# A gated delta rule with beta in the decay's exponent, the inverse applied after the state product, and the next head's key root moved ahead

**Profiler page.** One profiled execution on the slowest core, in us unless ns is written; L12 is line 12 of the kernel. 1 busy time (PEld: TensorE's weight loads), 2 busy tenths in 40 slices (PEclk: granted clock), 3 DMA queues, 4 the chain that ended last, 5 costly groups with the idle time before them and its releaser, 6 DMA issues.

```text
span 1450.0 us, 24344 instructions
## 1 busy us (share of the span) xinstructions
PE 1419.7 (98%) x9400; PEld 1147.2 (79%) x9400; DVE 556.5 (38%) x1058; ACT 577.1 (40%) x987; POOL 550.8 (38%) x268
## 2 busy tenths in 40 slices
PE   5999999999999999999999999999999999999998
PEld 5977777777777888888888887778788888888887
DVE  3555666666644222220122225774322221022210
ACT  5654445545535242232223334875334232223221
POOL 2542333232322444344434444122345344434432
PEclk9999999999999999999999999999999999999999
DMA  6331111111110423233232243111233323422232
GB/s 234 122 112 60 60 60 45 59 44 46 52 56 25 124 95 105 89 90 109 97 106 78 80 125 95 45 49 45 77 109 102 102 69 102 135 87 88 76 93 78
DMA packets 39230, 124.15 MB, mean 86 GB/s; under 512 B 4192, under 2 KB 5472, under 8 KB 39136
## 3 DMA queue, kind: packets, MB, share of 16 engines
q1 hardware_dynamic: 38976, 122.55, 26.6%
q10 hardware_dynamic: 160, 0.26, 0.1%
HBM read 120.44 MB, written 2.10 MB: 85 GB/s over the span
## 4 chain that ended last, share of the span: by engine, by line
PE 93%; DVE 3%; ACT 2%; issue 1%; DMA 0%; DVEq 0%; SPq 0%; ACTq 0%
PE bank L623 79%; PE bank L953 1%; ACT ws L1256 1%; PE bank L824 1%; PE bank L981 1%; DVE ws L1723 1%; DVE ws L1720 1%; DVE act_lo L1720 1%; PE bank L801 1%; PE bank L1188 1%; PE bank L635 1%; PE bank L1212 1%; PE bank L870 1%; PE bank L1199 1%; PE bank L970 0%
## 5 line engine op out<-in xcount | busy, mean ns | idle before, releaser
L563 POOL TENSOR_TENSOR w_lo<-w_raw,w_hi 128x1024 fp32r<-128x1024 f32 (+1 forms) x248 | 529.8, 2152 | 770.5 <-ACT w_hi L1256 770.5
L623 PE MATMUL bank<-act_hi,w_hi 128*128 128x512 f32 (+1 forms) x1776 | 709.1, 399 | 3.9 <-DVE act_lo L1720 2.6
L623 PE MATMUL bank<-act_hi,w_lo 128*128 128x512 f32 (+1 forms) x1776 | 680.5, 383 | 0.0
L623 PE MATMUL bank<-act_lo,w_hi 128*128 128x512 f32 (+1 forms) x1776 | 679.8, 383 | 0.0
L623 PEld LDWEIGHTS bank<-act_hi,w_hi 128*128 128x128 f32 x1776 | 335.4, 189 | 71.3 <-issue 4.6
L623 PEld LDWEIGHTS bank<-act_hi,w_lo 128*128 128x128 f32 x1776 | 335.0, 189 | 65.6
L623 PEld LDWEIGHTS bank<-act_lo,w_hi 128*128 128x128 f32 x1776 | 335.8, 189 | 58.5 <-issue 2.9
L1256 ACT ACTIVATE w_hi<-w_raw 128x1024 fp32r<-128x1024 f32 (+1 forms) x248 | 228.7, 952 | 92.7 <-PE bank L623 90.6
L1714 DVE TENSOR_TENSOR ws<-bank,ws 128x512 f32<-128x512 f32 x110 | 75.9, 691 | 333.9 <-PE bank L623 323.7
L1256 ACT ACTIVATE ws<-ws 128x512 f32<-128x512 f32 (+2 forms) x120 | 79.7, 665 | 157.9 <-DVE ws L1714 111.8
L2062 DVE TENSOR_TENSOR xT<-xT,bank 128x512 f32<-128x512 f32 (+1 forms) x48 | 33.0, 687 | 258.2 <-PE bank L623 258.2
(11 more groups left out here) (178 smaller groups left out, 957.9 us busy)
## 6 DMA issues: line engine op xcount, KB each, us to landing
w_raw<-w_stream SPq DMA_DIRECT2D x154, 512.0 KB, 3.3
w_raw<-w_out SPq DMA_DIRECT2D x32, 384.0 KB, 3.2
w_raw<-w_down SPq DMA_DIRECT2D x32, 384.0 KB, 3.1
w_raw<-w_down SPq DMA_DIRECT2D x32, 320.0 KB, 3.1
ws<-x_in SPq DMA_DIRECT2D x1, 2048.0 KB, 8.5
ws<-mem_in SPq DMA_DIRECT2D x2, 512.0 KB, 4.8
out<-ws SPq DMA_DIRECT2D x1, 1024.0 KB, 4.2
out<-ws SPq DMA_DIRECT2D x1, 768.0 KB, 3.6
```

The costliest lines, as they stand in the source:

```text
L563: nc.gpsimd.tensor_tensor(w_lo[:, s, 0:width * P], w_raw[:, s, 0:width * P], w_hi[:, s, 0:width * P].bitcast(F32), ALU.subtract).then_inc( ...
L623: mm = nc.tensor.matmul(acc, wt[:, c % RING, wsl], at[:, act0(k0 + k), off:off + n], start=(start and k == 0 and m == 0), stop=(stop and k ...
```

**Starting point.**

| | before |
|---|---|
| median of 3 runs | 1452.02 us (1448.91 to 1452.94) |
| the profiled execution's own time | 1451.81 us |
| its span in the profile | 1450.0 us |
| TensorE busy (matmuls) | 1419.7 us, 98% |
| VectorE busy | 556.5 us, 38% |
| ScalarE busy | 577.1 us, 40% |
| GpSimd busy | 550.8 us, 38% |
| chain that ended last, by engine | PE 93%, DVE 3%, ACT 2%, issue 1% |
| mean granted TensorE clock | 0.999 of full speed |

**Computes.**

```python
g = jnp.cumsum(g, axis=-1)                      # within a chunk
decay = jnp.exp(jnp.where(tril, g[..., :, None] - g[..., None, :], -jnp.inf))
k_beta = k * beta[..., None]
v_beta = v * beta[..., None]
m = jnp.where(strict, jnp.einsum('bhncd,bhnsd->bhncs', k_beta, k) * decay, 0.0)
t_inv = lax.linalg.triangular_solve(eye + m, eye, left_side=True, lower=True, unit_diagonal=True)
u = t_inv @ v_beta
w = t_inv @ (k_beta * jnp.exp(g)[..., None])
attn_intra = jnp.where(tril, jnp.einsum('bhncd,bhnsd->bhncs', q, k) * decay, 0.0)
...
def step(state, inp):
    qd, kd, u_c, w_c, a_c, gl = inp
    v_new = u_c - jnp.einsum('bhcd,bhde->bhce', w_c, state)
    o = jnp.einsum('bhcd,bhde->bhce', qd, state) + jnp.einsum('bhcs,bhse->bhce', a_c, v_new)
    state = state * gl[..., None, None] + jnp.einsum('bhcd,bhce->bhde', kd, v_new)
    return state, o
```

**Change tried.** Beta is no longer a factor of rows: its logarithm is added to the exponent of the decay, so that the matrix of decayed key products has beta on the other side, and the query products take it along. The row of betas, and its broadcast by a second gate product, are gone. In the scan the kernel before formed the product of inverse and keys for all chunks ahead of the scan; now each chunk forms keys times state, subtracts it from the values on VectorE, and multiplies by the inverse. GpSimd makes the keys for it, from the normed keys and the row of decays. The pieces of filler, the key sums and the value transposes in the scan have other places, and the next head's key root (ScalarE) and normed keys (VectorE) stand ahead of the output's square and sum. The preparation of the gates at the start of the delta rule is rewritten to go with it (mostly left out here).

```diff
...
-        def pick(h, half):
-            return act_hi[P // 2 * half:P // 2 * (half + 1), 16:18, :].rearrange("p a c -> p (a c)")[:, h * P:(h + 1) * P]
-        def rows(half):
-            return act_hi[P // 2 * half:P // 2 * (half + 1), 18, :]
+        def pick(h):
+            return act_hi[0:HB, 16:18, :].rearrange("p a c -> p (a c)")[:, h * P:(h + 1) * P]
+        gate_rows = act_hi[0:HB, 18, :]
...
+                pool.wait_ge(S.kn_done, h + 1)
+                if due(h):
+                    pool.wait_ge(S.x_mm, (NT - 1) * h)
+                nc.gpsimd.tensor_tensor(w(KBG), w(KN), w(EG), ALU.mult).then_inc(S.kbg_done, 1)
...
-                for half in range(2):
-                    nc.tensor.matmul(psum(D[2 + half]), pick(h, half), rows(half), start=True, stop=True
-                                     ).then_inc(S.gb_done, 1)
+                nc.tensor.matmul(psum(D[2]), pick(h), gate_rows, start=True, stop=True).then_inc(S.gb_done, 1)
...
-                pe.wait_ge(S.kb_done, h + 1)
                 for t in range(NT):
-                    mm = nc.tensor.matmul(bank[:, D[1], t * P:(t + 1) * P], tt(KN, t), tt(PM, t), start=True, stop=True)
+                    mm = nc.tensor.matmul(bank[:, D[1], t * P:(t + 1) * P], tt(KN, t), tt(KN, t), start=True, stop=True)
...
                 for t in range(NT):
-                    mm = nc.tensor.matmul(bank[:, D[2], t * P:(t + 1) * P], tt(KBG, t), tt(ZZ, t), start=True, stop=True)
-                mm.then_inc(S.nw_mm, 1)
-                for t in range(NT):
                     n = NT * h + t
                     if due(n):
                         pe.wait_ge(S.v_done, n)
-                    v_acc = bank[:, D[3], 0:P]
-                    mm = nc.tensor.matmul(v_acc, tt(ZZ, t), tt(VB, t), start=True, stop=(t == 0))
                     if t:
-                        if t < NT - 1:
-                            fill(23 + 2 * t, 24 + 2 * t)
-                        elif h + 1 < DN_HEADS:
-                            key_sums_dn(h + 1)
-                        pe.wait_ge(S.nw_done, h + 1)
                         pe.wait_ge(S.s_done, 3 * h + t)
-                        mm = nc.tensor.matmul(v_acc, tt(MM, t), state[:], start=False, stop=True)
-                    mm.then_inc(S.v_mm, 1)
+                        nc.tensor.matmul(bank[:, D[2], 0:P], tt(KBG, t), state[:], start=True, stop=True
+                                         ).then_inc(S.x_mm, 1)
+                        fill(*((26, 27), (29, 30), (31, 32))[t - 1])
+                        pe.wait_ge(S.x_done, 3 * h + t)
+                    nc.tensor.matmul(bank[:, D[3], 0:P], tt(ZZ, t), tt(VB, t), start=True, stop=True
+                                     ).then_inc(S.v_mm, 1)
                     o_acc = bank[:, D[5], t * P:(t + 1) * P]
                     pe.wait_ge(S.qd_done, h + 1)
                     if t:
                         nc.tensor.matmul(o_acc, state[:], tt(EG, t), start=True, stop=False)
-                    fill(min(24 + 2 * t, 29), min(25 + 2 * t, 30))
+                    if t < NT - 1:
+                        fill(24 + 3 * t, 25 + 3 * t)
+                    elif h + 1 < DN_HEADS:
+                        value_transposes(h + 1)
                     pe.wait_ge(S.v_done, n + 1)
                     if t < NT - 1:
                                          start=True, stop=True).then_inc(S.s_mm, 1)
                     pe.wait_ge(S.at_done, h + 1)
                     mm = nc.tensor.matmul(o_acc, ws[:, E0, t * P:(t + 1) * P], tt(AT, t), start=(t == 0), stop=True)
+                    if t < NT - 2:
+                        fill(25 + 3 * t, 26 + 3 * t)
+                    elif t == NT - 2 and h + 1 < DN_HEADS:
+                        key_sums_dn(h + 1)
                 mm.then_inc(S.o_done, 1)
-                fill(30, 32)
-                if h + 1 < DN_HEADS:
-                    value_transposes(h + 1)
...
                 act.preload_act_table_set("natural_log_exp_and_others")
+                if following:
+                    rr_k(h + 1)
                 act.wait_ge(S.o_done, h + 1)
                 if not following:
                     a(w(E1), psum(D[5]), ACT.Square).then_inc(S.osq, 1)
                     return
                 a(psum(D[0]), psum(D[5]), ACT.Square).then_inc(S.osq, 1)
-                rr_k(h + 1)
...
+            V.tensor_scalar(dn(LNB), ba_ps[:, 0:DN_HEADS, :], -1.0, None, ALU.mult).then_inc(S.ba_dve, 1)
...
+            stt(dn_s[:, NG, :], bank[:, D[1], 0:32], -1.0, dn_s[:, LNB, :], ALU.mult, ALU.subtract).then_inc(S.ba_dve, 1)
...
-                dve.wait_ge(S.gb_done, 2 * h + 2)
-                dve.wait_ge(S.kn_done, h + 1)
-                mul(w(PM), w(KN), psum(D[3])).then_inc(S.kb_done, 1)
                 dve.wait_ge(S.eg_done, h + 1)
                 V.tensor_tensor(w4(DD), psum4(D[2]), over_tiles(NEG_LOWER), ALU.add).then_inc(S.dm_pre, 1)
                 if due(h):
                     split_o(h - 1)
                 dve.wait_ge(S.vtr_done, h + 1)
-                mul(w4(VB), psum4(D[4]), dn_bcast(BETA, h)).then_inc(S.vb_done, 1)
+                cp(w(VB), psum(D[4])).then_inc(S.vb_done, 1)
                 dve.wait_ge(S.dm_done, NT * h + NT)
                 dve.wait_ge(S.gg_done, 2 * h + 1)
                 mul(psum(D[1]), psum(D[1]), w(DD)).then_inc(S.mt_done, 1)
                 if due(h):
                     o_finish(h - 1)
                 dve.wait_ge(S.ktr_done, h + 1)
-                mul(w4(KBG), psum4(D[5]), dn_bcast(NBEG, h)).then_inc(S.kbg_done, 1)
                 mul(w4(KDEC), psum4(D[5]), dn_bcast(EDEC, h)).then_inc(S.kdec_done, 1)
                 fill(0, 1)
                 for k in range(1, LEVELS):
                         fill(1, k - 2)
                 dve.wait_ge(S.gg_done, 2 * h + 2)
                 mul(w(AT), psum(D[0]), w(DD)).then_inc(S.at_done, 1)
-                dve.wait_ge(S.nw_mm, h + 1)
-                cp(w(MM), psum(D[2])).then_inc(S.nw_done, 1)
                 for t in range(NT):
+                    if t:
+                        dve.wait_ge(S.x_mm, 3 * h + t)
+                        sub(tt(VB, t), tt(VB, t), bank[:, D[2], 0:P]).then_inc(S.x_done, 1)
                     dve.wait_ge(S.v_mm, NT * h + t + 1)
                     cp(tt(E0, t), bank[:, D[3], 0:P]).then_inc(S.v_done, 1)
                     if t == NT - 1:
                         break
-                    fill(2, t + 1)
+                    if t:
+                        fill(2, t + 1)
                     dve.wait_ge(S.s_mm, 3 * h + t + 1)
                     if t == 0:
                         cp(state[:], bank[:, D[4], 0:P]).then_inc(S.s_done, 1)
                         dve.wait_ge(S.s_done, 3 * h + t)
                         stt(state[:], state[:], dn(GL)[:, h, t:t + 1], bank[:, D[4], 0:P], ALU.mult, ALU.add
                             ).then_inc(S.s_done, 1)
+                    if t == 0:
+                        fill(2, 1)
                     if following and t == 1:
                         split_k(h + 1)
+                if following:
+                    normed_k(h + 1)
                 squares_ = psum(D[0]) if following else w(E1)
                 dve.wait_ge(S.osq, 2 * h + 1)
                 dve.wait_ge(S.q_sq, h + 1)
                 fill(3)
                 dve.wait_ge(S.sz_done, h + 1)
                 stt(w(SZ), psum(D[5]), col("out_norm"), w(SZ), ALU.mult, ALU.mult).then_inc(S.o_t1, 1)
-                if following:
-                    normed_k(h + 1)
...
```

More of the change, by code:

```diff
@@ L218, in yoco_kernel @@
             dm_done = sem("dm_done")
-            kb_done = sem("kb_done")
             vtr_done = sem("vtr_done")
@@ L236, in yoco_kernel @@
             tz_done = sem("tz_done")
-            nw_mm = sem("nw_mm")
-            nw_done = sem("nw_done")
+            x_mm = sem("x_mm")
+            x_done = sem("x_done")
             v_mm = sem("v_mm")
@@ L411, in yoco_kernel @@
         raw_values = ws[:, KR, MEM_LEN:]
-        BETA, GG, GCUM, GL, EDEC, NBEG, TMP1, TMP2 = range(8)
+        NG, GG, _, GL, EDEC, LNB, TMP1, TMP2 = range(8)
         def dn(i):
@@ L462, in yoco_kernel @@
                    (range(6, 8), range(0)))
-        def row_cols(half):
-            return ws[:, KBG, SEQ // 2 * half:SEQ // 2 * (half + 1)].rearrange("p (t c) -> p t c", t=NT)
+        row_cols = ws[:, KBG, 0:NT * HB].rearrange("p (t c) -> p t c", t=NT)
         def each_head(body):
@@ L760, in delta @@
                 if h == 0:
-                    pe.wait_ge(S.rw_done, 2)
+                    pe.wait_ge(S.rw_done, 1)
                     pe.wait_ge(S.pick_done, 2)
@@ L897, in _ @@
             proj_dn(0, 2)
-            pe.wait_ge(S.rw_cols, 7)
+            pe.wait_ge(S.rw_cols, 5)
             pe.wait_ge(S.ba_copied, 1)
             for t in range(NT):
-                for half, right in enumerate((TRIU, IDENT)):
-                    mm = nc.tensor.matmul(bank[P // 2 * half:P // 2 * (half + 1), D[3], t * P:(t + 1) * P],
```

(43 more changed lines are left out.)

**Forecast.** TensorE was taken as the bound: 9.3 us gained and 9 to 13 us lost, mostly waiting at head seams, so 0 to 4 us slower. Forecast 1453.5 us, range 1447 to 1459.

**Outcome.** About level: a run takes 0.17% more time than it did.

The changed kernel takes 1453.11 us (median of 20 runs, 1451.40 to 1454.58) against 1451.10 us for the kernel before on the same chip: ratio 1.0017, 95% interval 1.0011 to 1.0023, so 0.17% slower. The profiled execution took 1453.59 us, its span is 1451.8 us.

A forecast was written before the change was run, and what follows sets the result against it.

The forecast's parts named there:

- the main gain: Whole delta rule: less TensorE work, 1.1 us a head or 8.8 us over eight, 9.3 us with the start.
- the main wait: Seam between heads: TensorE waits at the key transposes for VectorE's gating of the output, at least 8.8 us in seven heads.
- Two smaller terms: About 0.5 us gained at the kernel's start; up to 0.5 us more wait a seam from key root and normed keys.
- The forecast's way to a faster kernel: Seam: the output's chain gets through sooner, half the wait vanishes, 1447 us; chance of over 0.3% faster 0.22.
- TensorE is the bound: Ahead of each scan: TensorE runs almost without a gap, so removing four products counts in full, 0.89 us.
- The gain as a whole: Each head: four products and one of two gate products go from TensorE, 1.1 us a head, 8.8 us over eight.
- Half a microsecond won at the start of the delta rule: Start of the kernel: small products removed from TensorE save about 0.5 us, an estimate.
- Fillers cover the new hop in the scan: Scan: the new hop of state product, subtraction and inverse gets a filler of about 0.8 us, which should cover it.
- TensorE then waits at least 1.25 us at each seam: Key transposes: only about 1.9 us of work stands before them while the output is gated; 8.8 us in seven heads.
- The key root and normed keys, moved ahead: Seam: standing ahead of the output's square and sum, they may push the gating by up to 0.5 us more a head.
- The last head adds 1 us: Last head: without key sums to fill, it may add 1 us.

**Why the prediction was right, and which of its terms were off.**

The prediction was 1453.5 us, 0 to 4 us slower: 9.3 us of TensorE's work gained, 9 to 13 us lost in a new wait. Measured were 1453.11 against 1451.10 us, 2.0 us slower, and the main gain and the main wait stood where they had been put. That the number came so near is in part luck. Two smaller terms were wrong, in the delta rule the profiles show a loss of only 0.8 us, and what is left of the 2.0 us goes in all likelihood to TensorE's granted clock, which was in no term.

The main cause of the outcome is a wait of TensorE for VectorE at the seam between two heads: 9.1 us in seven seams. The key transposes go to the bank that holds the output, and wait until VectorE has gated it (multiplied it by its gate and norm weight). With the transposes in a bank that the change had left free, and the wait for the gating seven fillers later, where it cost 0.2 us at most, the kernel took 1444.59 us, 8.5 us less than the changed kernel and 0.5% less than the kernel before. So the change removes about 8.6 us of work in seven heads and gives it back in that one wait. The forecast's way to a faster kernel, that the output would be gated sooner than before, did not come: the gating ends 3.33 us after the start of the last output product, before it was 3.16 us.

Step by step:

- TensorE is the bound, so that the four products of keys and inverse that it loses count in full at 0.89 us a head: right. Put back alone, they cost 0.90 us a head between gate products (one stands at the start of each head), and the kernel took 1459.30 us, 6.2 us more.
- The gain as a whole, 1.1 us a head: a little low. Gate product to gate product, the kernel without the seam's wait is 8.6 us under the kernel before in seven heads, 1.2 us each.
- Half a microsecond won at the start of the delta rule, a term that no row stood behind: wrong. The eight small products of the gate rows (sixteen matmul instructions) took 1.09 us as a group before, and the four that are left (eight instructions) take the same 1.09 us. The removed ones, which wrote the other half of the rows of the bank, had cost nothing.
- Fillers cover the new hop in the scan: right for seven heads, where TensorE waits nowhere inside the scan. But the cover is what the gain was paid with. Three new hops a head took three pieces of filler, two of them from behind the last output product; the value transposes that had stood there as well went into the scan for the third.
- TensorE then waits at least 1.25 us at each seam: right, 9.1 us in seven seams is 1.3 us.
- The key root and normed keys, moved ahead, may push the gating by up to 0.5 us and lengthen each wait by as much: the push is there, the cost is not. With both put back in their old place alone, the gating ended 0.35 us sooner (2.98 instead of 3.33 us behind the output product), but TensorE's waits at the transposes grew from 9.1 to 10.0 us and the kernel took 1452.97 us, no different. The step left out that the transposes need the normed keys as well. VectorE has four operations there in a row, of some 0.6 us each, and TensorE waits for the last one in either order. With one of the four moved behind the gating the waits fell from 9.1 to 5.0 us.
- The last head adds 1 us: 1.6 us was measured from its gate product to the last output sums (39.2 against 37.6 us). One more wait at the transposes (1.3 us) and three in and behind the last scan (0.3, 0.2 and 0.8 us) are set against 0.89 us of products and 0.2 us of a gate product.

These terms leave the delta rule 0.8 us slower (273.4 against 274.2 us for seven heads, 39.2 against 37.6 us for the last), and the whole is 2.0 us slower by the medians. The other 1.2 us have a likely cause that no run isolates: TensorE's granted clock is 0.9968 on average in 20 runs of the changed kernel, and 0.9953 to 0.9975 in the six kernels tried from it, against 0.9979 in 44 runs of the kernel before that stood beside those. The difference of 0.0011 is 1.6 us of 1451 us, an estimate from the mean clock, and about one fall of the clock more in each run.

In the two profiled executions the falls can be counted, and they explain what the delta rule does not. One stands right behind the last head: two products that took 1.10 us take 2.08 us, and the fall costs 1.7 us.

```profile
424.82 2.08 PE L875 MATMUL bank<-ws,sq_c 128*128 128x512 f32 x2 [0.84 <-DVE ws L1960]
```

```profile
426.20 1.10 PE L882 MATMUL bank<-ws,sq_c 128*128 128x512 f32 x2
```

These are the same two products in the changed kernel and in the one before, on TensorE's timeline; ahead of the first TensorE had stood idle for 0.84 us. To let the first memory query's square run sooner, in the hope of closing that wait, took it only from 0.84 to 0.62 us and left the time at 1452.90 us.

Another stands in the second layer, which the change does not touch. Both kernels wait there for ScalarE for 2.3 us; behind that wait the clock fell in the changed kernel and not in the one before:

```profile
889.22 2.08 PE L1150 MATMUL bank<-ws,sq_c 128*128 128x512 f32 x2 [2.31 <-ACT ws L1248]
```

```profile
888.96 1.13 PE L1158 MATMUL bank<-ws,sq_c 128*128 128x512 f32 x2 [2.30 <-ACT ws L1256]
```

From these products to the next pair of their kind it is 9.62 us against 8.07, so this fall costs about 1.5 us. With 2.2 us less ahead of the delta rule, 0.8 more in it, and 1.7 and 1.5 more in the two falls, the spans of 1451.8 and 1450.0 us are accounted for. The profiles of all seven kernels with the change show the fall in the second layer, the one profile of the kernel before does not; whether it falls there in other executions, and why the changed kernels' clock is lower, stays open.

**What to carry to other kernels.**

Where an engine is kept busy by a fixed stock of filler, a longer chain of dependencies is paid in filler: count the hops that a rewrite adds, and look at the place that the fillers come from, since the next wait stands there. When work on the bound engine shrinks, the work that had been hidden behind it (here four operations of VectorE on the way to a shared accumulator bank) can become the bound; a bank that the rewrite sets free is the first thing to spend on it (8.5 us here). Ahead of the seam, the sum of what stood in the other engine's queue mattered more than its order: one operation less shortened each wait by 0.6 us, another order moved it by 0.1 us.

**What the runs showed of the hardware.**

- A group of sixteen matmul instructions with 64 columns of weights each, in two halves of the array's columns, takes as long as a group of eight in one half: 1.09 us. The gate rows on TensorE's timeline, before and after:

```profile
103.94 1.09 PE L903 MATMUL bank<-sq_c,ws 128*64 128x128 f32 x16
```

```profile
101.79 1.09 PE L895 MATMUL bank<-sq_c,ws 128*64 128x128 f32 x8
```

- The granted clock differs between executions of one kernel: its mean over an execution reads from 0.995 to 0.998 in 20 runs of the changed kernel, and from 0.997 to 0.999 in 44 runs of the kernel before. In the eight profiles the falls stand at four places only, around 20, 52, 425 and 890 us. In the kernel with one operation moved in VectorE's queue the 20 us around 430 and around 890 us read 0.91, as in the changed kernel; in the kernel before they read 1.00. The changed kernel, then the kernel before:

```profile
420.00:440.00 20.00, 18.69 (x88) 14.41 (x86) 8.41 (x14) 11.59 (x26) 5.58 (x3) 0.91 0.11 31
880.00:900.00 20.00, 17.12 (x66) 12.28 (x65) 12.58 (x16) 8.79 (x15) 5.76 (x3) 0.91 0.25 74
```

```profile
420.00:440.00 20.00, 19.92 (x106) 16.20 (x105) 9.23 (x14) 9.88 (x26) 5.59 (x3) 1.00 0.11 27
880.00:900.00 20.00, 17.13 (x73) 12.71 (x72) 12.69 (x17) 10.31 (x17) 5.49 (x3) 1.00 0.29 92
```

- One such fall, to 0.59 on average over the 4.19 us behind the last head, cost 1.7 us (4.19 against 2.48 us): most of that stretch ran at 1.2 rather than 2.4 GHz. That the gate has only these two levels is what the Trainium skill states on its page "TensorE: Matmul & The Clock Gate", section "What's actually happening", and the times of the two products (2.08 and 1.10 us) agree. The page also says there that the moment at which the clock changes does not follow the kernel's start and so varies from run to run; that the same wait of 0.8 us ends in a fall in the profiles of two kernels (the changed one, and the one with an operation moved in VectorE's queue), and in none of the three with the transposes moved, the four products put back or the key root put back, agrees with that. The fall in the second layer, behind 2.3 us of waiting, stands in all seven profiles of kernels with the change; whether that is chance, the one profile of the kernel before cannot tell.
